# Value projections of a decoder trunk in chunks of 512 rows by 512 columns, over two PSUM banks a pair

## The edit

Value chunks become 512 rows by 512 columns. Chunks i = 0, 1 form a pair that covers all 1024 rows of columns 0 to 511 (heads 0 and 1), chunks 2, 3 a pair for heads 2 and 3. A pair accumulates into two banks, one for each half of the tokens, which its first chunk takes; the reading of both banks (with the bias for `v`) comes after its second chunk, as two operations of 128x512 in place of, for `v`, four of 128x256 and, for `xv`, two of 128x512. A matmul moves 512 columns, and a chunk has 24 in place of 48. In the order, `xv` 1 moves ahead of the cross-attention's query chunks. `X_OUT_AFTER`, which ties the outputs of the heads to chunks `xq` 3, `xv` 2 and `xv` 3, is as it was. The core of the diff:

```diff
@@ -55,8 +55,8 @@
 MIX += [("gb", 0), ("gb", 1), ("pw", 0), ("gb", 2), ("gb", 3)] + [("wp", i) for i in range(2)]
 MIX += [("gc", i) for i in range(4)] + [("wm", i) for i in range(4)]
 MIX += [("ga", i) for i in range(4)] + [("wc", i) for i in range(2)]
-MIX += [("wo", i) for i in range(4)] + [("xk", i) for i in range(4)] + [("xv", 0)]
-MIX += [("xq", i) for i in range(4)] + [("xv", i) for i in range(1, 4)] + [("xo", i) for i in range(4)]
+MIX += [("wo", i) for i in range(4)] + [("xk", i) for i in range(4)] + [("xv", i) for i in range(2)]
+MIX += [("xq", i) for i in range(4)] + [("xv", i) for i in range(2, 4)] + [("xo", i) for i in range(4)]
 N_MIX = len(MIX)
 AT = {key: c for c, key in enumerate(MIX)}
 QK = [(kind, hd) for hd in range(4) for kind in ("q", "k")]
...
@@ -103,7 +103,10 @@
 
     steps = []
     for c, (kind, i) in enumerate(MIX):
-        steps.append((("chunk", c), 2 if kind in ("pw", "wp", "wc") else 1))
+        if kind in ("v", "xv"):
+            steps.append((("chunk", c), 2 - 2 * (i % 2)))
+        else:
+            steps.append((("chunk", c), 2 if kind in ("pw", "wp", "wc") else 1))
         if c == HIDDEN_T:
             steps.append(("hidden_t", 4))
     plan, last, n = {}, [None] * 4, 0
...
@@ -639,8 +646,10 @@
                 return gate_used, 4 + i + 1
             if kind == "wc":
                 return y_done, 2 * i + part + 1
-            return {"cb": b_sig, "ca": u_done, "v": v_done, "pu": pool_pre, "z": z_done, "pw": pw_done, "wo": h_mix, "xk": xk_done,
-                    "xv": xv_done, "xq": xq_done, "xo": h_att}[kind], i + 1
+            if kind in ("v", "xv"):
+                return (v_done if kind == "v" else xv_done), i + part + 1
+            return {"cb": b_sig, "ca": u_done, "pu": pool_pre, "z": z_done, "pw": pw_done, "wo": h_mix, "xk": xk_done,
+                    "xq": xq_done, "xo": h_att}[kind], i + 1
 
         def flat(a):
             return a.rearrange("p c t -> p (c t)")
...
@@ -1161,7 +1170,8 @@
 
             def x_value(layer, j, hd):
                 multiplied(layer, j)
-                dve.tensor_copy(vx[:, :, hd, 0:DH], bank(("chunk", j))[:, :].rearrange("p (t e) -> p t e", t=TT)).then_inc(xv_done.sem, 1)
+                for tt in range(TT):
+                    dve.tensor_copy(vx[:, tt, hd - 1:hd + 1, 0:DH], bank(("chunk", j - 1), tt)[:, :].rearrange("p (e d) -> p e d", e=2)).then_inc(xv_done.sem, 1)
 
             def x_probs(layer, hd):
                 dve.wait_ge(xs_mul.sem, xs_mul.at(layer, hd + 1))
...
@@ -1201,13 +1211,13 @@
                 if j == GATE_ROWS + 6:
                     dve.wait_ge(if_tr.sem, if_tr.at(layer, 1))
                     dve.tensor_copy(gcols[:, :], ps[6][:, 0:16]).then_inc(gcols_done.sem, 1)
-                if kind == "v":
-                    hd = i
+                if kind == "v" and i % 2:
                     multiplied(layer, j)
                     dve.wait_ge(vb_in.sem, vb_in.at(layer, 16))
+                    c0 = (i - 1) * DH
                     for tt in range(TT):
-                        ins = dve.tensor_tensor(vx[:, tt, hd, 0:DH], bank(("chunk", j))[:, tt * DH:(tt + 1) * DH], vb_pool[:, hd * DH:(hd + 1) * DH], ALU.add)
-                    ins.then_inc(v_done.sem, 1)
+                        dve.tensor_tensor(vx[:, tt, i - 1:i + 1, 0:DH], bank(("chunk", AT["v", i - 1]), tt)[:, :].rearrange("p (e d) -> p e d", e=2),
+                                          vb_pool[:, c0:c0 + 2 * DH].rearrange("p (e d) -> p e d", e=2), ALU.add).then_inc(v_done.sem, 1)
                 if kind == "ca":
                     multiplied(layer, j)
                     dve.wait_ge(b_sig.sem, b_sig.at(layer, i + 1))
...
@@ -1277,7 +1287,7 @@
                         dve.scalar_tensor_tensor(b_lo[:, k, :], mem_t[:, k, :], col(2, R_MEMG + k), as_f32(b_hi[:, k, :]), ALU.mult, ALU.subtract).then_inc(mem_lo.sem, 1)
                 if j == XK0 + 1:
                     norm(layer, 1, R_NORM + 8, a_hi, a_lo)
-                if kind == "xv":
+                if kind == "xv" and i % 2:
                     x_value(layer, j, i)
                 if kind == "xq":
                     multiplied(layer, j)
...
@@ -1566,16 +1576,18 @@
                                     k == 0 and i % 2 == 0, k == blocks - 1)
                 ins.then_inc(pe_chunk.sem, 1)
 
-            def project_tokens(layer, c, xh, xl):
+            def project_tokens(layer, c, i, xh, xl):
 
                 pe.wait_ge(lo_done.sem, lo_done.at(layer, c + 1))
-                take_banks(layer, ("chunk", c))
-                wh, wl = weights(c, KB)
-                for k in range(KB):
+                first = AT[MIX[c][0], i - i % 2]
+                if i % 2 == 0:
+                    take_banks(layer, ("chunk", c))
+                wh, wl = weights(c, 4)
+                for k in range(4):
+                    x = 4 * (i % 2) + k
                     for tt in range(TT):
                         t = slice(tt * P, (tt + 1) * P)
-                        ins = three(bank(("chunk", c))[:, tt * T:(tt + 1) * T], xh[:, k, t], xl[:, k, t], wh[:, k, :], wl[:, k, :],
-                                    k == 0 and tt == 0, k == KB - 1)
+                        ins = three(bank(("chunk", first), tt)[:, :], xh[:, x, t], xl[:, x, t], wh[:, k, :], wl[:, k, :], x == 0, x == KB - 1)
                 ins.then_inc(pe_chunk.sem, 1)
 
             def sum_squares(layer, n, j):
...
@@ -1620,7 +1632,7 @@
                 pe.wait_ge(wdk_done.sem, wdk_done.at(layer, hd + 1))
                 if hd:
                     pe.wait_ge(hid_done.sem, hid_done.at(layer, hd))
-                pe.wait_ge(v_done.sem, v_done.at(layer, hd + 1))
+                pe.wait_ge(v_done.sem, v_done.at(layer, 2 * (hd // 2) + 2))
                 s = wdk[:, hd % 2, :]
                 pe.matmul(ps[6][:, 0:DH + 1], s[:, 0:P], vx[:, 0, hd, :], start=True, stop=True)
                 pe.matmul(ps[7][:, 0:DH + 1], s[:, P:T], vx[:, 0, hd, :], start=True, stop=False)
...
@@ -1664,7 +1676,7 @@
 
             def x_output(layer, hd):
                 pe.wait_ge(xp_c.sem, xp_c.at(layer, hd + 1))
-                pe.wait_ge(xv_done.sem, xv_done.at(layer, hd + 1))
+                pe.wait_ge(xv_done.sem, xv_done.at(layer, 2 * (hd // 2) + 2))
                 if hd in (1, 2):
                     pe.wait_ge(xo_lo.sem, xo_lo.at(layer, hd))
                 for e in range(2):
...
@@ -1676,7 +1688,7 @@
             def chunk(layer, c):
                 kind, i = MIX[c]
                 if kind == "v":
-                    project_tokens(layer, c, a_hi, a_lo)
+                    project_tokens(layer, c, i, a_hi, a_lo)
                 elif kind == "pw":
                     pe.wait_ge(pool_lo.sem, pool_lo.at(layer, 1))
                     pe.wait_ge(lo_done.sem, lo_done.at(layer, c + 1))
```

More of the change, by code:

```diff
@@ L430, in chunk_source @@
             kind, i = MIX[c]
-            first = {"cb": C_B, "ca": C_A, "q": C_Q, "k": C_K, "v": C_V, "pu": C_POOL, "z": C_Z, "ga": C_G, "gb": C_G + D, "gc": C_G + 2 * D}
+            if kind in ("v", "xv"):
+                name, c0 = ("w_in", C_V) if kind == "v" else ("xa_wv", 0)
+                rows, c0 = slice((i % 2) * 512, (i % 2 + 1) * 512), c0 + (i // 2) * 512
+                return at_layer(w[name], layer)[:, rows, c0:c0 + 512].rearrange("o (k p) n -> p (o k) n", p=P)
+            first = {"cb": C_B, "ca": C_A, "q": C_Q, "k": C_K, "pu": C_POOL, "z": C_Z, "ga": C_G, "gb": C_G + D, "gc": C_G + 2 * D}
             if kind in first:
@@ L437, in chunk_source @@
                 return half({"wp": "w_pool_out", "wc": "w_conv_out"}[kind], i)
-            return cols({"wm": "w_mlstm_out", "wo": "w_out", "xk": "xa_wk", "xv": "xa_wv", "xq": "xa_wq", "xo": "xa_wo"}[kind], i * T)
+            return cols({"wm": "w_mlstm_out", "wo": "w_out", "xk": "xa_wk", "xq": "xa_wq", "xo": "xa_wo"}[kind], i * T)
         def ff_source(j):
@@ L1713, in chunk @@
                 elif kind == "xv":
-                    project_tokens(layer, c, b_hi, b_lo)
+                    project_tokens(layer, c, i, b_hi, b_lo)
                 elif kind == "xo":
```

## The computation

```python
D_MODEL, SEQ, N_MEM, DEPTH = 1024, 256, 256, 2      # 4 heads of 256 in both attentions

def mixer_values(xn, w_in, b_in):                   # in each layer
    proj = xn @ w_in + b_in                         # all projections of the mixer in one product
    # m_v: columns 3584 to 4607 of it, (256, 1024); with m_q, m_k and the gates it goes to
    return mlstm_chunkwise(heads(m_q), heads(m_k) * 256 ** -0.5, heads(m_v), ig, lf)

def memory_cross_attention(hn, mem_n, wq, wk, wv, wo):
    q, k, v = hn @ wq, mem_n @ wk, mem_n @ wv       # each (256, 1024), 4 heads of 256
    p = softmax(q k^T * 256 ** -0.5)
    return (p @ v) @ wo

# a layer: h += mixer(norm(h)); h += cross_attention(norm(h), mem_n);
#          h += dense SwiGLU (layer 0) or top-2-of-8 SwiGLU experts (layer 1)
```

## Where the time went without the edit

| | us |
|---|---|
| median of 3 runs | 2134.59 (2134.33 to 2136.53) |
| profiled execution, its own time | 2137.52 |
| its span | 2135.5 |
| mean granted clock of TensorE | 0.979 |

### One profiled run, no edit

One profiled execution on the slowest core, in us unless ns is written; L12 is line 12 of the kernel. 1 busy time (PEld: TensorE's weight loads), 2 busy tenths in 40 slices (PEclk: granted clock), 3 DMA queues, 4 the chain that ended last, 5 costly groups with the idle time before them and its releaser, 6 DMA issues.

```text
span 2135.5 us, 33558 instructions
## 1 busy us (share of the span) xinstructions
PE 2055.0 (96%) x12929; PEld 1867.7 (87%) x12929; DVE 1632.6 (76%) x1696; ACT 1300.0 (61%) x1133; POOL 15.4 (1%) x71
## 2 busy tenths in 40 slices
PE   8998999999998998999989999999999999999996
PEld 8998999889998997999978888888888888888885
DVE  6998765454446998665469888898988889898886
ACT  6664454344435565454347777777777777777774
POOL 0000000000000000000000000000000000000000
PEclk9999999999999999999979999999999999999998
DMA  8545455445554544445339999999999999999992
GB/s 251 172 131 177 139 163 173 133 138 181 188 181 143 161 142 158 155 161 178 107 132 347 381 329 376 328 373 340 363 374 324 379 331 373 336 367 373 327 376 109
DMA packets 309516, 526.73 MB, mean 247 GB/s; under 512 B 13566, under 2 KB 156582, under 8 KB 309414
## 3 DMA queue, kind: packets, MB, share of 16 engines
q1 hardware_dynamic: 309414, 525.29, 70.6%
HBM read 524.21 MB, written 1.05 MB: 246 GB/s over the span
## 4 chain that ended last, share of the span: by engine, by line
PE 88%; DVE 5%; ACT 3%; issue 3%; SPq 1%; DMA 0%; DVEq 0%; ACTq 0%
PE ps L1537 27%; PE ps L1539 27%; PE ps L1538 27%; DVE w_lo L1023 1%; ACT w_hi L664 1%; PE ps L1866 1%; ACT w_hi L671 1%; PE ps L1940 1%; DVE c L1089 1%; PE ps L1652 1%; PE ps L1672 1%; PE ps L1584 1%; PE ps L1928 0%; PE ps L1929 0%; PE ps L1615 0%
## 5 line engine op out<-in xcount | busy, mean ns | idle before, releaser
L1023 DVE TENSOR_TENSOR w_lo<-raw,w_hi 128x2048 fp32r<-128x2048 f32 (+1 forms) x330 | 753.0, 2282 | 345.8 <-ACT w_hi L664 281.9
L1537 PE MATMUL ps<-w_hi,a_hi 128*128 128x512 f32 (+1 forms) x1472 | 566.1, 385 | 0.6 <-DVE h L1407 0.4
L1539 PE MATMUL ps<-w_hi,a_lo 128*128 128x512 f32 (+1 forms) x1472 | 560.5, 381 | 0.0
L1538 PE MATMUL ps<-w_lo,a_hi 128*128 128x512 f32 (+1 forms) x1472 | 559.7, 380 | 0.0
L664 ACT ACTIVATE w_hi<-raw 128x2048 fp32r<-128x2048 f32 (+1 forms) x159 | 301.5, 1897 | 318.8 <-PE ps L1539 311.0
L1537 PE MATMUL ps<-a_hi,w_hi 128*128 128x256 f32 x1520 | 439.7, 289 | 22.2 <-DVE xf L1140 11.7
L1538 PE MATMUL ps<-a_lo,w_hi 128*128 128x256 f32 x1520 | 433.8, 285 | 0.0
L1539 PE MATMUL ps<-a_hi,w_lo 128*128 128x256 f32 x1520 | 433.5, 285 | 0.0
L671 ACT ACTIVATE w_hi<-raw 128x2048 fp32r<-128x2048 f32 x171 | 328.4, 1920 | 123.2 <-PE ps L1539 123.2
L1539 PEld LDWEIGHTS ps<-w_hi,a_lo 128*128 128x128 f32 x1472 | 276.5, 188 | 53.7
L1537 PEld LDWEIGHTS ps<-w_hi,a_hi 128*128 128x128 f32 x1472 | 276.7, 188 | 51.6 <-DVE w_lo L1023 0.8
(11 more groups left out here) (285 smaller groups left out, 2190.9 us busy)
## 6 DMA issues: line engine op xcount, KB each, us to landing
raw<-in_moe_w SPq DMA_DIRECT2D x171, 1024.0 KB, 5.6
raw<-in_w_in SPq DMA_DIRECT2D x68, 1024.0 KB, 5.3
mem_t<-in_moe_w SPq DMA_DIRECT2D x56, 1024.0 KB, 5.1
area<-in_moe_w SPq DMA_DIRECT2D x56, 1024.0 KB, 5.3
xf<-in_moe_w SPq DMA_DIRECT2D x56, 1024.0 KB, 5.1
raw<-in_ffn_w SPq DMA_DIRECT2D x33, 1024.0 KB, 5.3
raw<-in_w_mlstm_out SPq DMA_DIRECT2D x8, 1024.0 KB, 4.9
raw<-in_w_out SPq DMA_DIRECT2D x8, 1024.0 KB, 5.0
```

Of the source, the lines that this page charges most:

```text
L1023: return dve.tensor_tensor(dst, whole, as_f32(hi), ALU.subtract)
L1537: pe.matmul(dst, wh, xh, start=start, stop=False, skip_group_check=True)
L1538: pe.matmul(dst, wh, xl, start=False, stop=False, skip_group_check=True)
L1539: return pe.matmul(dst, wl, xh, start=False, stop=stop, skip_group_check=True)
```

## Forecast, written ahead of the run

TensorE was taken to bound the mixer's value chunks. Waits and clock 13.6 us, plus cross-attention 4.0, less 5.0 saved by shorter matmuls, gave 12.6 us slower: 2147 us, range 2141 to 2152.

## On the chip

New time over old: 1.0065, so slower.

The kernel with the change takes 2149.38 us (median of 5 runs) against 2134.98 us before: ratio of the times 1.0065, 95% interval 1.005 to 1.008, so 14.4 us slower. One of the five runs with the change took 2559.28 us at a mean granted clock of 0.744, where the others had 0.977, and is not in the ratio. The profiled execution took 2149.38 us, its span is 2147.3 us. That of before, at 2137.52 us, lay 2.5 us above its own median, so the difference of the two spans, 11.8 us, comes out smaller than that of the medians.

A forecast was written before the change was run, and what follows sets the result against it.

The forecast's parts named there:

- A value chunk of 24 wide matmuls saves 0.31 us: Value chunks of mixer and cross-attention: 24 512-column matmuls take some 5.45 us against 5.75; 16 chunks save 5.0 us in all.
- The third value chunk waits 5.9 and 4.3 us: Mixer: TensorE waits for VectorE's late read of the first pair's two banks, 5.9 us in one layer, 4.3 in layer 1.
- The second pair's reading just meets its bank's next user: Mixer, after the third value chunk's wait: the next pair's read just meets its bank's next user; no loss was counted.
- A stall costs 1.7 us of clock: Behind each of the mixer's two waits TensorE also loses clock, an estimated 1.7 us each, 3.4 us in the sum.
- The end of the cross-attention costs 2 us a layer: Both last heads wait for two copies, and head 2's matmuls no longer run inside the wait: about 2 us a layer, 4 in both.
- Nothing later takes the loss back: After the mixer: no later TensorE wait seems to absorb the loss, since VectorE is level with TensorE again by 100 us.

## Looking back

### Why the prediction was right, and which of its terms were small

The change made the kernel 14.4 us slower, 2149.38 us; 12.6 us slower was predicted, and a range of 2141 to 2152 us. The main cause is that the first pair of the mixer's value chunks holds two PSUM banks until VectorE, some 10 us behind, has read it, and that the next pair takes the same banks: TensorE stands still for 5.79 us in layer 0 and 4.15 us in layer 1, and runs at half its clock for a while behind each wait. With the first pair in two banks that nothing else used, everything else of the change left in place, the kernel took 2136.39 us against 2136.45 before, so the loss was gone. The rest of the change about cancels: the cross-attention's part alone measured 2.3 us over before, the mixer's part alone with its first pair in free banks 1.3 us under, each with an interval of some 2 us. With the reading 2.45 us earlier in VectorE's order, some 6 of the 14.4 us came back.

- **A value chunk of 24 wide matmuls saves 0.31 us.** Right to 0.01 us, 4.8 us for 16 chunks where the sum had 5.0. The second value chunk takes 5.46 us (61.19 to 66.65) where it took 5.76 (61.38 to 67.14), 0.30 us less: a 512-column matmul goes out every 0.227 us, two 256-column ones every 0.240. By the formula of the Trainium skill, "TensorE: Matmul & The Clock Gate", section "Wait — 56ns, not 53.3ns?", the two would differ by one fixed 2.5 ns, an estimated 0.06 us a chunk. The traces here have 13 ns, five times that, and decide.
- **The third value chunk waits 5.9 and 4.3 us.** Right, and the main term: the waits are 5.79 and 4.15 us. In the kernel before, VectorE's lag is not a wait of TensorE's: TensorE was busy 100% of the stretch (30.0 of 30.0 us from 60.5), because each bank came round only after four chunks. What showed the lag was the time between a chunk's last matmul and the reading of its result (67.1 and 77.5), set against the time to the next user of the bank.
- **The second pair's reading just meets its bank's next user.** Right: there is no wait there with the change. VectorE was reading the pair from 105.41, and the next chunk's first matmul came at 106.28. With the first pair in free banks, and so without the first wait, TensorE waited 1.09 us there in layer 0.
- **A stall costs 1.7 us of clock.** Too small, and the largest part of the 1.8 us by which the sum fell short. The chunks behind the two waits took 8.29 and 7.84 us where 5.50 is the full-clock time: 2.8 and 2.3 us, 5.1 in all, against 3.4. The 1.7 was read off eight attention matmuls behind a 3.35 us wait, which filled 3.6 us; behind the 5.79 us wait 5.7 us passed at 1.2 GHz. For the 3.35 us wait the price was right: in layer 1 of the kernel before the same wait cost 1.8 us, 0.56 in the attention matmuls (2.45 us where 1.89 is usual) and 1.26 in the 144 matmuls behind them. It was the step from that wait to the longer ones that failed. The granted clock behind the 5.79 us wait was 0.50. The Trainium skill, "TensorE: Matmul & The Clock Gate", section "What's actually happening", has half rate as the state that the engine falls back to when it is idle, and this row agrees; a wait of 2.77 us with no low clock behind it is told below.
- **The end of the cross-attention costs 2 us a layer.** The mechanism was right: both last heads now wait for both copies, 5.20 us where one waited 3.35. The size was a little low: last value chunk to output projection grew by 2.8 us in layer 0 and by 3.9 in layer 1, of which 1.3 came back, since before the following 144 matmuls had begun at the low clock (18.72 us against 17.46). With the mixer's chunks as before, the cross-attention's part of the change cost 2.3 us (interval 0 to 4) net of its 2.4 us of shorter matmuls, so some 4.7 us without that gain, where the sum had 4.0.
- **Nothing later takes the loss back.** Nearly right: from layer 0's first output projection chunk to layer 1's first value chunk 0.9 us of 8.9 came back. It seems to belong to the cross-attention's part: this stretch took 268.4 and 268.3 us in the two traces with the cross-attention as before, and 267.5 to 267.9 in the four with its chunks changed. Why is open.

### What to carry to other kernels

In these runs VectorE's lag of some 10 us cost nothing as long as every bank it read came round later than that. So before a change makes results larger, joins them in pairs, or reads them later, compare the time from the last write to the read in the trace with the new time to the buffer's next user. A list of waits does not show this slack. And price a stall of TensorE at its length and the low clock behind it, against a gain of 0.3 us a chunk: 1.7 to 1.8 us behind waits of 3.35 us, 2.3 behind 4.15 and 2.8 behind 5.79. Behind shorter waits the cost went from 0.1 to 1.6 us, and not by their length.

### What the runs showed of the hardware that was not expected

The length of a wait does not alone decide whether the clock falls: behind 2.77 us of standing still the granted clock stayed at 1.00 and the chunk took 5.57 us; behind 1.77 us, in the same kernel and ahead of the same kind of chunk, it fell to half (1.2 GHz) 0.8 us after work had begun again, until 720.15, which cost 1.6 us. This was the kernel with the change in which VectorE reads the first pair ahead of the convolution. Ahead of both waits TensorE had been busy without a gap at a granted clock of 1.00, for 33 us (from 40.0) and for 24 us (from 690.0). Why only one of them was followed by the low clock is open, and no run set out to tell them apart.
